# Even mixer: three output projections replaced by one of eight matmuls per bank, with three chunks of x kept in DRAM meanwhile

### Which function is being tuned?

```python
def even_mixer(h, w_in, b_f, conv_w, w_out, sconv_ctx, past):
    z = h @ w_in
    xa, gb, gc, q, k, v, fl = jnp.split(z, E_SPLITS, axis=-1)
    ca, new_sconv = causal_dwconv(gc * xa, sconv_ctx, conv_w)
    ya = gb * ca                                   # 512 columns
    ...
    yb = ...forgetting attention, 8 heads x 64...  # 512 columns
    y = jnp.concatenate([ya, yb], axis=-1) @ w_out # 1024 x 1024
    return y, k, v, logf, new_sconv

# in run_trunk, for each layer
x = x + 0.5 * swiglu(rmsnorm(x, ffn1_g), ...)
h = rmsnorm(x, mix_g)
y = even_mixer(h, ...)        # odd layers: another mixer
x = x + y
x = x + 0.5 * swiglu(rmsnorm(x, ffn2_g), ...)
```

### What does the change do?

The first projection (even_out_a) and the "po" units of heads 4 and 5 are gone. At the end of attention one projection runs, even_out: for each position tile and each of the 8 output chunks, eight matmuls (ewo 0 to 7) go to one bank of seven in turn, and VectorE adds the bank to xT once. So yaT and all four chunks of ybT are held until then, and Qa and Ka move into chunks 5 to 7 of xT. Those three chunks are written to DRAM tile by tile when the FFN before the mixer has made them, and read back from the last scores of head 7 on. The clearing of Qa and Ka on GpSimd moves from after the convolution to after the norm that opens the mixer. The weights ewo 0 to 3 are loaded in two blocks of ring A behind the last of ewa.

```diff
+HELD = 5
-    out_units = [("po", c, t, 0) for c in range(DC) for t in range(5)]
-        more = [("v", j, 1, 0) for j in range(17)] if h == 2 else out_units[20 * (h - 4):20 * (h - 3)] if h in (4, 5) else []
+        more = [("v", j, 1, 0) for j in range(17)] if h == 2 else []
...
-    items.extend(("B", ("ewo", k)) for k in range(4))
     items.extend(("B", ("ewv", 2 + k)) for k in range(2))
     items.extend(("A", ("ewa", 6 + pr)) for pr in range(4))
     items.extend(("B", ("ewo", 4 + k)) for k in range(4))
+    items.extend(("A", ("ewoa", k)) for k in range(2))
...
+        yaT = cv.bf16(4 * NT).rearrange("p (c n) -> p c n", c=4)
         Vb = [cv.bf16(17 * 192).rearrange("p (j n) -> p j n", j=17) for _ in range(3)]
-        Qa = [cv.bf16(NT) for _ in range(3)]
-        Ka = [cv.bf16(NT) for _ in range(3)]
-        ybT = cv.bf16(3 * NT).rearrange("p (c n) -> p c n", c=3)
+        ybT = cv.bf16(4 * NT).rearrange("p (c n) -> p c n", c=4)
+        qk_home = xT[:, HELD:DC, :].rearrange("p c n -> p (c n)").bitcast(BF16)
+        Qa = [qk_home[:, NT * k:NT * (k + 1)] for k in range(3)]
+        Ka = [qk_home[:, NT * (3 + k):NT * (4 + k)] for k in range(3)]
...
+            def even_out():
+                banks = (3, 7, 0, 1, 2, 4, 5)
+                srcs = [yaT[:, k, :] for k in range(4)] + [ybT[:, k, :] for k in range(4)]
+                for name in [("ewoa", 0), ("ewoa", 1)] + [("ewo", k) for k in range(4, 8)]:
+                    pe.wait_ge(*of("load", *name))
+                pe.wait_ge(*of("ya", 3, 4))
+
+                def tile_fn(t):
+                    t0, n = TT[t]
+                    pe.wait_ge(*of("yb", 7, t))
+                    for c in range(DC):
+                        b = banks[count["y"] % 7]
+                        count["y"] += 1
+                        take(b, ("pres", "yb", c, t))
+                        for k in range(8):
+                            ins = mm(PS[b][:, :n], wB(("ewo", k))[:, c * 128:(c + 1) * 128], srcs[k][:, t0:t0 + n], k == 0, k == 7)
+                        ins.then_inc(*sig(f"ps{b}", "py", "yb", c, t))
+
+                tail(2, tile_fn)
...
-                project("yb1", [("ewo", 6), ("ewo", 7)], [ybT[:, 2, :], ybT[:, 0, :]], lambda t: ("yb", 7, 4), (4, 5), 2)
+                even_out()
...
             def even_attn():              # ScalarE
-                act.wait_ge(*of("py", "ya", DC - 1, 4))
+                act.wait_ge(*of("ya", 3, 4))
...
+            def even_out():               # VectorE
                 def one(c, t):
                     t0, m = TT[t]
+                    key = ("py", "yb", c, t)
                     dve.wait_ge(*of(*key))
+                    if c == HELD:
+                        dve.wait_ge(*of("x get", t))
                     dve.tensor_tensor(out=xT[:, c, t0:t0 + m], in0=PS[b][:, :m], in1=xT[:, c, t0:t0 + m],
+                                      op=ALU.add).then_inc(*sig("res", "pres", "yb", c, t))
+                tail(2, one)
...
-            pool.wait_ge(*of("ya", 3, 4))
-            pool.wait_ge(*of("scs out", 2))
...
+            pool.wait_ge(*of("x put", 4))
+            pool.wait_ge(*of("xn", 1, 4, DC - 1))
             for k, tile in enumerate(Qa + Ka):
...
+            for t, (t0, n) in enumerate(TT):
+                sp.wait_ge(*of("res", 0, LG, DC - 1, t))
+                sp.dma_start(out=xe_d[:, :, t0:t0 + n], in_=xT[:, HELD:DC, t0:t0 + n]).then_inc(*dsig("mv2_5", "x put", t))
...
+            sp.wait_ge(*of("s", 7, NSTEP - 1))
+            for t, (t0, n) in enumerate(TT):
+                sp.dma_start(out=xT[:, HELD:DC, t0:t0 + n], in_=xe_d[:, :, t0:t0 + n]).then_inc(
+                    *dsig(("mv2_4", "mv2_6", "mv2_7", "mv1_6", "mv1_7")[t], "x get", t))
```

More of the change, by code:

```diff
@@ L45 @@
 BASE = XN_W + 512
-EVEN_SLOT = {("ewl",): 10, ("ewv", 0): 11, ("ewv", 1): 0, ("ewv", 2): 1, ("ewv", 3): 2, ("ewo", 0): 3, ("ewo", 1): 4,
-             ("ewo", 2): 5, ("ewo", 3): 6, ("ewo", 4): 7, ("ewo", 5): 8, ("ewo", 6): 0, ("ewo", 7): 1}
+EVEN_SLOT = {("ewl",): 10, ("ewv", 0): 11, ("ewv", 1): 0, ("ewv", 2): 1, ("ewv", 3): 2,
+             ("ewo", 4): 7, ("ewo", 5): 8, ("ewo", 6): 0, ("ewo", 7): 1}
 CK_SLOT = (3, 5)
@@ L282, in build_program @@
     tz_d = nc.dram_tensor("toeplitz", [32, 128, CK * 128], BF16, kind="Internal").ap()
+    xe_d = nc.dram_tensor("x_even", [128, 3, NT], F32, kind="Internal").ap()
     x_d = nc.dram_tensor("x_kept", [128, DC - KEPT, NT], F32, kind="Internal").ap()
@@ L370, in build_program @@
         cv = Carver(BASE)
+        yaT = cv.bf16(4 * NT).rearrange("p (c n) -> p c n", c=4)
+        off_v = cv.off
         Vb = [cv.bf16(17 * 192).rearrange("p (j n) -> p j n", j=17) for _ in range(3)]
-        off_q = cv.off
-        Qa = [cv.bf16(NT) for _ in range(3)]
-        Ka = [cv.bf16(NT) for _ in range(3)]
-        ybT = cv.bf16(3 * NT).rearrange("p (c n) -> p c n", c=3)
+        ybT = cv.bf16(4 * NT).rearrange("p (c n) -> p c n", c=4)
+        qk_home = xT[:, HELD:DC, :].rearrange("p c n -> p (c n)").bitcast(BF16)
+        Qa = [qk_home[:, NT * k:NT * (k + 1)] for k in range(3)]
+        Ka = [qk_home[:, NT * (3 + k):NT * (4 + k)] for k in range(3)]
         pT = [cv.bf16(512) for _ in range(4)]
@@ L384, in build_program @@
         rl = rstd
-        sq_even = arena[:, off_q:off_q + DC * 256].bitcast(BF16).rearrange("p (c n) -> p c n", c=DC)
+        sq_even = arena[:, off_v:off_v + DC * 256].bitcast(BF16).rearrange("p (c n) -> p c n", c=DC)
         ringB_flat = ringB.ap().rearrange("p a b -> p (a b)")
@@ L496, in wB @@
         def wB(name):
+            if name[0] == "ewo" and name[1] < 4:
+                return ringA[:, place[("ewoa", name[1] // 2)][1], 1024 * (name[1] % 2):1024 * (name[1] % 2) + 1024]
             return ringB[:, place[name][1], :]
@@ L514, in w_source @@
                 return owv_in[:, rest[0], :], 512
+            if kind == "ewoa":
+                return ewo_in[rest[0] * 256:(rest[0] + 1) * 256, :].rearrange("(m p) n -> p m n", p=128), 2048
             if kind == "ewo":
@@ L611, in ffn @@
                         tail([1, 3, 4, 6][i], tile_fn)
[L613 to L617, removed]
-                    t0, n = TT[t]
[L619 to L627, removed]
-                    for c in range(DC):
[L629 to L639, removed]
+            def even_out():
[5 more added lines that the diff above has]
+                def tile_fn(t):
+                    t0, n = TT[t]
+                    pe.wait_ge(*of("yb", 7, t))
+                    for c in range(DC):
+                        b = banks[count["y"] % 7]
[5 more added lines that the diff above has]
+                tail(2, tile_fn)
             def even_conv():
@@ L692, in forget_rows @@
                     ins.then_inc(*sig(f"ps{6 + w}", "frow", w))
-            def even_out_a():
-                project("ya", [("ewo", k) for k in range(4)], [yaT[:, k, :] for k in range(4)],
-                        lambda t: ("ya", 3, t), (6, 7))
             def even_attn():
@@ L765, in even_attn @@
                         mm(PS[wb][0:17, 0:128], negm[:, 0:17], ident_b[:], True, True).then_inc(*sig(f"ps{wb}", "mtr", i))
[L766 to L776, removed]
                     elif kind == "qk":
@@ L997, in prog_pe @@
             even_conv()
-            even_out_a()
             even_attn()
@@ L1165, in even_attn @@
                 for t in range(5):
-                    norm_tile(2, t, lambda c, t: ("pres", "yb1", c, t))
+                    norm_tile(2, t, lambda c, t: ("pres", "yb", c, t))
             def odd_v():
@@ L1367, in ffn @@
                         tail([1, 3, 4, 6][i], lambda c, t, gi=gi: down(gi, c, t), i == 3)
-            def project(name, k=None):
+            def even_out():
                 def one(c, t):
                     t0, m = TT[t]
-                    key = ("py", name, c, t)
+                    key = ("py", "yb", c, t)
                     b = int(T.get(key)[0][2]) if key in known else 4
                     dve.wait_ge(*of(*key))
+                    if c == HELD:
+                        dve.wait_ge(*of("x get", t))
                     dve.tensor_tensor(out=xT[:, c, t0:t0 + m], in0=PS[b][:, :m], in1=xT[:, c, t0:t0 + m],
[L1376 to L1383, removed]
+                                      op=ALU.add).then_inc(*sig("res", "pres", "yb", c, t))
+                tail(2, one)
             def even_conv():
@@ L1484, in even_conv @@
                 finish(*last)
-                project("ya")
             def even_attn():
@@ L1501, in normalise @@
                     dve.wait_ge(*of("rl", h, Q))
-                    if h == 6 and Q == 0:
-                        dve.wait_ge(*of("py", "yb0", DC - 1, 4))
-                    dve.tensor_tensor(out=ybT[rows, (h // 2) % 3, Q * 512:Q * 512 + n], in0=PS[ob][rows, :n], in1=(rl if Q < 4 else rls)[rows, :n],
+                    dve.tensor_tensor(out=ybT[rows, h // 2, Q * 512:Q * 512 + n], in0=PS[ob][rows, :n], in1=(rl if Q < 4 else rls)[rows, :n],
```

(32 more changed lines are left out.)

### What does the profiler show before the change?

One profiled execution on the slowest core, in us unless ns is written; L12 is line 12 of the kernel. 1 busy time (PEld: TensorE's weight loads), 2 busy tenths in 40 slices (PEclk: granted clock), 3 DMA queues, 4 the chain that ended last, 5 costly groups with the idle time before them and its releaser, 6 DMA issues.

```text
span 2783.5 us, 46270 instructions; the slowest of 8 cores (2769.1 to 2783.5 us)
## 1 busy us (share of the span) xinstructions
PE 2637.7 (95%) x15779; PEld 1449.1 (52%) x15779; DVE 1281.9 (46%) x2356; ACT 764.5 (27%) x1459; POOL 260.0 (9%) x366
## 2 busy tenths in 40 slices
PE   7999999998988987999999999999999879999998
PEld 3555555545454443555555555555545535555554
DVE  4334244667657756243342623324376733424326
ACT  5110103213756574101102311010253342010113
POOL 2320210023010000000000000000001200000000
PEclk9999999999999997999999999999999989999999
DMA  6531331173031030313213032131372682031113
GB/s 153 89 67 30 71 51 26 11 79 63 21 58 25 21 43 1 57 20 58 37 21 61 9 57 45 25 49 29 74 192 61 139 133 50 16 62 35 31 31 123
DMA packets 117645, 154.85 MB, mean 56 GB/s; under 512 B 50512, under 2 KB 88816, under 8 KB 117424
## 3 DMA queue, kind: packets, MB, share of 16 engines
q0 software_dynamic: 49760, 90.14, 21.8%
q1 hardware_dynamic: 66512, 60.05, 8.2%
q10 hardware_dynamic: 1152, 1.70, 0.2%
HBM read 204.96 MB, written 35.29 MB: 86 GB/s over the span
## 4 chain that ended last, share of the span: by engine, by line
PE 84%; DVE 6%; issue 4%; DMA 3%; ACT 2%; POOL 1%; SPq 0%; DVEq 0%; ACTq 0%; POOLq 0%
PE ps L536 84%; DVE arena L1538 2%; DMA xT<-x_kept 1%; DMA yd_phases<-arena 1%; DVE arena L1322 1%; DVE xT L1375 0%; DMA xT<-xT_in 0%; DVE arena L1604 0%; POOL arena L1848 0%; DVE arena L1504 0%; ACT arena L1147 0%; DVE arena L1586 0%; DMA yT<-arena 0%; SPq L2137 0%; DVE arena L1531 0%
## 5 line engine op out<-in xcount | busy, mean ns | idle before, releaser
L536 PE MATMUL ps<-arena,poolA 128*128 128x416 bf16 (+1 forms) x8320 | 1477.1, 339 | 8.6 <-DVE arena L1322 3.3
L536 PEld LDWEIGHTS ps<-arena,poolA 128*128 128x128 bf16 x8320 | 812.8, 98 | 653.7 <-issue 25.4
L536 PE MATMUL ps<-arena,poolB 128*128 128x416 bf16 (+2 forms) x4416 | 770.8, 331 | 36.7 <-DVE xT L1761 13.4
L1357 DVE TENSOR_TENSOR arena<-ps,arena 128x416 bf16<-128x416 f32 (+1 forms) x440 | 258.7, 588 | 943.3 <-PE ps L536 943.3
L1050 ACT ACTIVATE arena<-ps 128x416 bf16<-128x416 f32 (+1 forms) x440 | 226.2, 514 | 1416.5 <-PE ps L536 1415.7
L536 PEld LDWEIGHTS ps<-arena,poolB 128*128 128x128 bf16 x4416 | 410.5, 98 | 382.0 <-issue 82.4
L1346 DVE SCALAR_TENSOR_TENSOR xT<-ps,xT 128x416 f32<-128x416 f32 (+1 forms) x640 | 376.1, 588 | 206.5 <-PE ps L536 206.4
L536 PE MATMUL ps<-arena 128*128 128x512 bf16 (+8 forms) x1410 | 265.2, 301 | 43.7 <-DVE arena L1504 13.7
L1878 POOL DMA_DIRECT2D poolA<-wgu x88 | 48.1, 547 | 1599.0 <-PE ps L536 1548.3
L536 PEld LDWEIGHTS ps<-arena 128*128 128x128 bf16 (+3 forms) x1410 | 114.7, 99 | 153.7 <-issue 119.8
L1322 DVE SCALAR_TENSOR_TENSOR arena<-xT,pv_sb,arena 128x416 bf16<-128x416 f32 (+3 forms) x280 | 172.7, 650 | 42.6 <-ACT arena L1034 40.4
(11 more groups left out here) (138 smaller groups left out, 823.7 us busy)
## 6 DMA issues: line engine op xcount, KB each, us to landing
poolA<-wgu POOLq DMA_DIRECT2D x88, 512.0 KB, 6.1
poolB<-wd POOLq DMA_DIRECT2D x88, 256.0 KB, 9.3
xT<-xT_in SPq DMA_DIRECT2D x32, 208.0 KB, 12.8
yT<-arena SPq DMA_DIRECT2D x32, 208.0 KB, 2.1
toeplitz<-arena SPq DMA_DIRECT2D x32, 160.0 KB, 5.2
poolA<-ewa POOLq DMA_DIRECT2D x10, 512.0 KB, 11.0
xT<-toeplitz SPq DMA_DIRECT2D x4, 1280.0 KB, 19.9
x_kept<-xT SPq DMA_DIRECT2D x4, 1248.0 KB, 5.6
```

The lines of the kernel that those rows point to most:

```text
L536: return pe.matmul(out, lhsT=lhsT, rhs=rhs, start=start, stop=stop, skip_group_check=True)
L1357: dve.tensor_tensor(out=hT[gi % 2][:, fl, t0:t0 + m], in0=PS[2 + b][:, :m], in1=sg[b][:, :m], op=ALU.mult).then_inc(*sig("h", "h", i, f, t))
```

### How long did it take before?

| | us |
|---|---|
| median of 3 runs | 2788.56 (2788.15 to 2789.34) |
| the profiled execution | 2785.02 |
| its span on the slowest core | 2783.5 |
| TensorE busy (matmuls) | 2637.7, 95% of the span |
| VectorE busy | 1281.9, 46% |
| ScalarE busy | 764.5, 27% |
| share of TensorE in the chain that ended last | 84% |
| output adds of the first and last projection, 80 of them | 46.5 busy, 20.3 idle before them |

### What was predicted before the run?

Something other than TensorE was taken to set part of the pace in three places, whose 320 matmuls move into one dense run. Start -35, heads 4 and 5 -18, last projection +16.5: -36.5, so 2752 us, range 2742 to 2766.

### Faster or slower?

The edit hardly moved the run time (-0.35%).

The kernel after takes 0.9965 of the time before, 95% interval 0.9953 to 0.9977: 2778.8 us where it was 2788.6, or 10 us faster.

The account below looks back on a forecast made before the run.

Parts of the forecast that it names:

- The first projection goes and attention starts at once: Attention's start: without the projection behind the convolution, 37.8 us of TensorE, attention follows directly; 3 us given back, -35 us.
- its strongest way to a slower kernel: Late fetch of x or last projection at 0.72 clock, plus attention's start stalling 15 us: 2791 us; chance of slower 0.02.
- The clearing on GpSimd: Before attention: clearing queries and keys hides in the convolution; no time of its own in the sum.
- the give-back: Attention's start: VectorE's last gates and three memsets come ahead of its first copies, 3 us given back.
- Heads 4 and 5 lose 20 units each: Attention heads 4 and 5: 20 "po" units cost 9 us by heads 4 and 6, head 5's as much; -18 us.
- The last projection: End of attention: grows from 80 to 320 matmuls, 62 us plus some 5 at the end, 67 against 50.5, +16.5.
- The round trip of x through DRAM is free: Storing x beside the FFN's tail and fetching it from before the last values on lies beside other work; no cost.

### Why was the prediction wrong?

The prediction was 2752 us (2742 to 2766), 36.5 us faster; the kernel became 0.35% faster, 2778.8 us. The direction was right, the size a quarter of what was forecast. The main cause: small transfers, slow beside the weight loads, had been hidden behind the first projection and became the wait that opens attention. A state store of 1 KB took 25 us from issue to landing and held VectorE for 22.2 us and TensorE for 25.2 us on the slowest core. With four weight loads and the cached keys held back until these transfers had landed, and the first half of the output weights loaded later, the kernel took 0.9906 of the time before instead of 0.9965, 16 us of the 27 that were missing.

Point by point:

- The first projection goes and attention starts at once, 35 us won, with 3 us given back for VectorE's gates and memsets. This step failed, by 16 us. From the convolution's end to the last scores of head 0 the median core won 19.2 us. The prediction counted VectorE's own work and left out what VectorE has to wait for before its memsets: the landing of the state stores, 17.5 us after their issue already in the kernel before, behind a projection of 38 us. It had this stall only in its strongest way to a slower kernel, 15 us for "clearing and state transfers", and gave that little weight. The clearing on GpSimd did hide in the convolution, as forecast.
- Even with no wait on the stores the give-back was mis-sized. With the loads held and the state columns copied away, VectorE clears its buffers 4.3 us after the convolution, and head 0 ends 89.0 us after it. That is 32.5 us won, not 35. The forecast pause is there, 3.5 us of TensorE on every core. Not counted was the granted clock behind it: on the one core where it stayed at 1.00 head 0 ended after 88.3 us, on the one with the lowest, 0.93, after 91.6. The rest is not explained.
- Heads 4 and 5 lose 20 units each, 9 us each, 18 us. They lost 8.1 and 8.7 us. Right; the reading that a head with the same other work (head 6) prices these units held.
- The last projection: 67 us against 50.5, so 16.5 us more. It was 17.5 us more, from 55.5 to 73.0, both counted from head 7's last scores to the next FFN's first gate, a stretch 5 to 6 us longer than the one that was forecast. Right. TensorE was busy for 57.93 of the 60 us from 1040 to 1100 us, at a granted clock of 0.94 to 1.00, where it had been busy 36.15 of 48.7 us at 0.72.
- The round trip of x through DRAM is free. Right in itself: no engine of the profiled core waited for it. But the change also loads the first half of the output weights at a new time, in head 2, and the prediction said nothing of that. The loads met the 4 KB row of maxima that opens head 3: it took 7.2 us instead of 1.8 and TensorE, which had not waited for it before, waited 4.9 us; the granted clock over the head was 0.94 instead of 1.00, and the head grew from 52.0 to 58.9 us on the median core. With these loads after head 5 it was 54.2 us: 52.0 on the core that did not wait, 53.2 to 53.5 on three that waited 1.1 to 1.4 us at a clock of 1.00, and 54.9 to 55.2 on four where the clock fell to 0.50 for some 3 us behind a wait of 1.3 to 1.5 us. That a wait also lowers the clock was in no term of the sum.

The terms as measured: -19.2 for the start, -16.8 for heads 4 and 5, +17.5 for the last projection, +6.9 for head 3, +1.7 for heads 1, 2 and 6, together -9.9 us, and the ratio gives -9.8.

The stores were slow for the larger part by their company: a store of 0.5 KB took 1.4 us with no load in flight; the last state store took 7 to 25 us across cores beside the loads, and 3.5 to 11.8 us with the last four loads held. It bears out a rule of the Trainium skill, page "DMA: Bandwidth & Descriptors", section "Issuing engines are not separate DMA queues": transfers started by different engines run on the same 16 DMA engines and interleave. The trace agrees, by the 25 us beside the loads and the 3.5 to 11.8 us without them. That SyncE issued these stores, and GpSimd the loads, did not keep them apart. Whether it is the DMA engines or the memory behind them that was shared, no run separates. In the kernel before, the same loads held back changed nothing (ratio 1.0016, interval 0.9988 to 1.0045), so the slowness cost nothing while something long followed.

Open: why the store still took 11.8 us on one core with the held loads not even issued, the last 7 us of them with a DMA share of 0.00, and why TensorE still waits for head 3's row when no large load runs beside it.

### What carries over to other kernels?

Before taking out a long block of work that bounds nothing visibly, list the waits that it covers, above all small stores and loads that run beside large ones, and read how long they take from issue to landing, not how much they move. A transfer that must be waited for should be issued, and landed, ahead of bulk loads that are not yet needed; in the restructured kernel, moving four such loads and two later ones gave more than the restructuring itself had (16 us against 10), while in the kernel before, holding the four gave nothing. When one wait is removed, look which small transfer is waited for next: with only the state columns copied away, so that VectorE was free at once, TensorE waited 9.08 us for a forget-gate row, the start was 6.9 us shorter, and the kernel took 0.9963 of the time before, against 0.9965 without the copy. And count what a wait does to the clock behind it: with the late loads a pause of 1.3 to 1.5 us at the start of head 3 cost four cores 3 us.

### What was unexpected of the hardware?

A 1 KB store from SyncE landed after 25.0 us beside GpSimd's weight loads, while loads of 512 KB issued around it took a median of 16.0 us on the same core. And with the last four loads not yet issued it still took between 3.5 and 11.8 us on different cores of one execution. The last 7 of the 11.8 us passed at a DMA share of 0.00, and a store of the same size issued 0.4 us earlier landed after 3.7 us.

The granted clock can fall behind a very short pause of TensorE: waits of 1.3 to 1.5 us were followed by some 3 us at 0.50 on four cores, and waits of 1.1 to 1.4 us by none on three others of the same execution.
